# Hymba layer on one core: the entry's first x tile loaded in two parts, weight columns in three groups, six buffers for x

## The chip, the core and the metric

One core of a Trainium2 chip runs the whole layer as one program. The metric is device time in microseconds (us), median of several runs. The engines are TensorE (PE for matmuls, PEld for its weight loads), VectorE (DVE), ScalarE (ACT), GpSimd (POOL) and SyncE (SP), each with its own instruction queue; they meet only at semaphores. DMAs are issued from SP's queue (q1 in the profile) and from ScalarE's (q10).

## The reference, cut to what matters

One layer of a hybrid decoder, for 1024 prompt tokens and 8 x 8 sample tokens with the same weights:

```python
h = _rms_norm(x, attn_norm_g)
z = h @ w_in                       # q | k | v | a | g, from 1024 channels
q, k, v, a, g = jnp.split(z, [...], axis=-1)
attn, k_state, v_state = attend(_rms_norm(q, ...), _rms_norm(k, ...), v)   # three dilated windows
u = a * jax.nn.sigmoid(g)
c = silu(_layer_norm(_causal_depthwise(concat(conv_left, u), conv_w, conv_b), ...))
x = x + concat(attn, c) @ w_out
h = _rms_norm(x, ffn_norm_g)
x = x + (silu(h @ w_gate) * (h @ w_up)) @ w_down
```

The change touches only how the first two lines begin: the load of x, its split for TensorE, and the first product, of the columns a and g of `w_in` for the first 128 convolution channels.

## The kernel before, in words

Activations lie transposed: channels on the 128 partitions, the 1088 tokens (1024 prompt, 64 sample) along the free dimension. x has KT = 8 such tiles of 128 channels, 544 KB each. The tokens are worked on in three blocks, `BLOCKS` = (0, 364), (364, 362), (726, 362). Each fp32 operand of a product is split in a high and a low part of type fp32r, and a product is three matmuls (`mm3`, lines 451 to 453): high by high, high by low, low by high.

The entry, in the order of each queue:

- SP (from line 511) loads the gain `g1s`; x tile 0; of the first two weight pieces (a and g side, n = 0 and 1, 1024 columns: 8 tiles k of 128 columns each) the columns 128 to 1023; x tiles 1, 2 and 3. The x tiles share four buffers `xr`, so tiles 4 to 7 wait until the low part (`x_lo`) and the square (`xsq`) of the tile four before are done. Then it issues two more weight pieces (n = 2, 3) and the constants.
- ScalarE (from line 1258) issues the loads of columns 0 to 127 of both pieces (semaphores `k0_in`), makes their high parts (line 1263), and then for each tile the high part `xh` with the gain as scale (line 1267). After tile 0 come the high parts of the remaining 896 columns of both pieces (`high_rest`, line 1250); after every later tile k the square of tile k - 1 (`x_square`, line 1255; tile 0's goes to `rb`, the others' to the two buffers `xq`).
- VectorE (from line 1682) makes the low part of both pieces' first columns (line 1672), then of each tile k the low part `xl` (line 1684); after tile 0 the low parts of the 896 columns; from k = 2 on, the sum `rb` of the squares takes up tile k - 1's (`add_x_square`, line 1678, semaphore `x_ac`). The seventh addition closes it.
- GpSimd waits until both pieces' low parts and the seventh addition are done, then makes the low parts of pieces 2 and on (line 680).
- TensorE runs 18 products of ones (line 830), waits for the first columns, and then goes tile by tile. For each k it waits for `x_lo`, and at k = 1 for the low parts of the rest of the weights (`w_lo`). A tile is 18 matmuls: three blocks, two sides, three products. In tile k = 6, behind the a side of the third block, it sums the squares over the channels (`x_square_sums`, line 838), and it waits there for the seventh addition:

```python
            for k in range(KT):
                if k == 1:
                    pe.wait_ge(w_lo, 2)
                pe.wait_ge(x_lo, k + 1)
                for g in range(3):
                    for side in range(2):
                        last = ag(0, g, side, k)
                        ...
                        part = {(KT - 2, 2, 0): 0, (KT - 2, 2, 1): 3, (KT - 1, 0, 0): 6}.get((k, g, side))
                        if part is not None:
                            x_square_sums(range(part, part + 3))
```

From the sums come, by VectorE, ScalarE and TensorE in turn, the row factors `rb` with which VectorE scales the products that it takes out of PSUM (`glu_g`, `glu_a`, lines 1712 and 1715). Then the three other column groups c = 1 to 3 of a and g follow, the q, k, v products and attention with the convolution's taps (`uc`, line 1663) between them on VectorE, the output projection and the feed-forward part, a loop. None of that is changed. After column group 0 nothing waits for the entry but through these engines' order.

## Time and profile before

| | us |
|---|---|
| median of 3 runs | 1242.81 (1242.74 to 1242.86) |
| the profiled execution's own time | 1242.85 |
| its span | 1241.0 |
| TensorE busy | 1234.3 (99%) |
| VectorE busy | 851.0 (69%) |
| ScalarE busy | 458.1 (37%) |
| GpSimd busy | 509.0 (41%) |
| granted TensorE clock, mean | 1.0 of full |

Times in rows count from the span's start. A line of a timeline reads: start, duration, engine, line of the kernel, operation, tile written <- tiles read, shape, count, and in brackets how long the engine sat idle before it and who ended that. SPq and ACTq are issues of DMAs. In the DMA view the last number of a line is the time from issue to landing (the median where the count is over one).

### The profile page before, as it was taken

The page shows a single profiled execution, that of the slowest core. Times are in us where ns is not written, and L with a number is a line of the kernel's source. Part 1 is how long each engine was busy: PE and PEld are TensorE (multiplying, and loading weights), DVE is VectorE, ACT ScalarE, POOL GpSimd, SP SyncE. Part 2 cuts the span into 40 slices and gives each one's busy share as a digit, 9 for nine tenths or more (in the row PEclk, how much of TensorE's full clock was granted, in tenths as well). Part 3 has the DMA queues.
Part 4 walks back from the last instruction along what each step waited for, and adds up shares of the span by engine and source line. Part 5 has one row for each costly group of instructions (what it writes and reads, how often), then busy time and mean ns, then how long its engine had stood idle before and what let it go on. Part 6 is the DMA issues. An engine that isn't in the chain of part 4 may idle for free.

```text
span 1241.0 us, 26310 instructions
## 1 busy us (share of the span) xinstructions
PE 1234.3 (99%) x9696; PEld 1181.4 (95%) x9696; DVE 851.0 (69%) x1619; ACT 458.1 (37%) x1042; POOL 509.0 (41%) x429
## 2 busy tenths in 40 slices
PE   9999999999999999999999999999999999999999
PEld 9999988888887899999999999999999999999998
DVE  7699898989987756997554646464655564555546
ACT  7212545545556263443232313141323232232320
POOL 0232532332323035235554646464546455545540
PEclk9999999999999999999999999999999999999999
DMA  7225053434437020015252332324251516120213
GB/s 249 80 56 166 27 182 124 147 99 130 149 115 288 21 67 18 1 35 171 69 169 68 129 104 90 117 77 160 60 176 42 194 34 203 34 68 34 68 43 144
DMA packets 60737, 130.47 MB, mean 105 GB/s; under 512 B 15600, under 2 KB 28400, under 8 KB 60144
## 3 DMA queue, kind: packets, MB, share of 16 engines
q1 hardware_dynamic: 55648, 128.90, 31.6%
q10 hardware_dynamic: 5024, 0.68, 0.3%
q8 instruction: 43, 0.70, 0.2%
q14 instruction: 22, 0.18, 0.1%
HBM read 120.09 MB, written 43.28 MB: 132 GB/s over the span
## 4 chain that ended last, share of the span: by engine, by line
PE 97%; DVE 1%; ACT 1%; DMA 0%; issue 0%; POOL 0%; ACTq 0%; DVEq 0%
PE ps L451 29%; PE ps L452 28%; PE ps L453 28%; PE ps L955 2%; PE ps L924 1%; PE ps L990 1%; PE ps L997 1%; PE ps L974 1%; PE ps L920 1%; PE ps L934 1%; PE ps L902 1%; DVE uc L1663 1%; PE ps L1038 1%; PE ps L946 0%; DMA raw<-in_w_stream 0%
## 5 line engine op out<-in xcount | busy, mean ns | idle before, releaser
L700 POOL TENSOR_TENSOR ring<-rawf,ring 128x512 fp32r<-128x512 f32 x184 | 244.2, 1345 | 254.1 <-ACT ring L1557 246.6
L2151 DVE TENSOR_TENSOR y<-ps,y 128x362 f32<-128x362 f32 (+1 forms) x264 | 141.1, 536 | 116.9 <-PE ps L453 116.9
L1557 ACT ACTIVATE ring<-rawf 128x512 fp32r<-128x512 f32 x180 | 106.5, 623 | 267.4 <-PE ps L453 174.7
L1663 DVE SCALAR_TENSOR_TENSOR uc<-uc,small 128x1024 f32<-128x1024 f32 x240 | 192.4, 863 | 0.3
L451 PE MATMUL ps<-ah,ring 128*128 128x364 f32 (+1 forms) x528 | 172.6, 327 | 0.0
L452 PE MATMUL ps<-al,ring 128*128 128x364 f32 (+1 forms) x528 | 172.4, 327 | 0.0
L453 PE MATMUL ps<-ah,ring 128*128 128x364 f32 (+1 forms) x528 | 172.1, 326 | 0.0
L452 PE MATMUL ps<-ml_a,ring 128*128 128x272 f32 x384 | 110.9, 289 | 0.0
L453 PE MATMUL ps<-mh_a,ring 128*128 128x272 f32 x384 | 110.7, 288 | 0.0
L452 PE MATMUL ps<-ml_c,ring 128*128 128x272 f32 x384 | 110.6, 288 | 0.0
L453 PE MATMUL ps<-mh_c,ring 128*128 128x272 f32 x384 | 110.6, 288 | 0.0
L451 PE MATMUL ps<-mh_c,ring 128*128 128x272 f32 x384 | 110.5, 288 | 0.0
L451 PE MATMUL ps<-mh_a,ring 128*128 128x272 f32 x384 | 110.3, 287 | 0.0
L2132 DVE TENSOR_TENSOR tA<-ps,tA 128x272 f32<-128x272 f32 x80 | 34.3, 438 | 108.2 <-PE ps L453 108.2
L451 PE MATMUL ps<-wq,xh 128*128 128x384 f32 x288 | 101.0, 351 | 0.2 <-DVE wq L1784 0.2
L452 PEld LDWEIGHTS ps<-al,ring 128*128 128x128 f32 x528 | 99.3, 188 | 0.0
L451 PEld LDWEIGHTS ps<-ah,ring 128*128 128x128 f32 x528 | 99.2, 188 | 0.0
L453 PEld LDWEIGHTS ps<-ah,ring 128*128 128x128 f32 x528 | 99.1, 188 | 0.0
L453 PE MATMUL ps<-wq,xl 128*128 128x384 f32 x288 | 96.8, 336 | 0.0
L452 PE MATMUL ps<-wq,xh 128*128 128x384 f32 x288 | 96.8, 336 | 0.0
L737 POOL TENSOR_TENSOR small<-small 128x4 f32<-128x4 f32 x29 | 32.0, 1103 | 149.5 <-DVE small L1740 149.5
L2089 DVE TENSOR_TENSOR al<-sg,ah 128x272 fp32r<-128x272 f32 x88 | 77.5, 924 | 0.4 <-ACT ah L1528 0.2
(230 smaller groups left out, 3258.1 us busy)
## 6 DMA issues: line engine op xcount, KB each, us to landing
rawf<-in_w_ffn SPq DMA_DIRECT2D x132, 256.0 KB, 2.8
raw<-in_w_stream SPq DMA_DIRECT2D x26, 512.0 KB, 4.7
skt<-in_kT_c SPq DMA_DIRECT2D x32, 384.0 KB, 5.2
sv<-in_v_c SPq DMA_DIRECT2D x32, 384.0 KB, 4.9
xr<-in_xT SPq DMA_DIRECT2D x8, 544.0 KB, 5.5
out_yT<-y SPq DMA_DIRECT2D x7, 544.0 KB, 2.7
y<-in_xT SPq DMA_DIRECT2D x1, 3264.0 KB, 15.7
out_nv_p<-vn SPq DMA_DIRECT2D x32, 64.0 KB, 1.7
```

The costliest lines, as they stand in the source:

```text
L451: e.matmul(out, wh, mh_, start=first, stop=False)
L452: e.matmul(out, wh, ml_, start=False, stop=False)
L453: return e.matmul(out, wl, mh_, start=False, stop=last)
L700: pool.tensor_tensor(ring[:, slot, 1, :], src, ring[:, slot, 0, :].bitcast(F32), ALU.subtract).then_inc(fw_lo, 1)
L737: pool.tensor_tensor(r, r, neg_half.broadcast_to([P, 4]), ALU.pow).then_inc(z_rs, 1)
L902: pe.transpose(turned(j), zrows(z)[:, cols], ident[:]).then_inc(z_tr, 1)
L955: last = pe.transpose(bank(4 + h, P, c * P)[0:w, :], tb[:, n % 2, h * HW + c0:h * HW + c0 + w], ident[:])
L1557: act.activation(ring[:, slot_of(j), 0, :], rawf[:, r, :], ACT.Copy).then_inc(fw_hi, 1)
L1663: dve.scalar_tensor_tensor(out=dst, in0=src, scalar=w, in1=dst, op0=ALU.mult, op1=ALU.add).then_inc(s, 1)
L2089: dve.tensor_tensor(act_cols(al, f, th, sub), sg(f, th, sub), act_cols(ah, f, th, sub).bitcast(F32), ALU.subtract).then_inc(gu_lo, 1)
L2132: dve.tensor_tensor(out, a, b, ALU.subtract if name == "C21" else ALU.add).then_inc(s_c, 1)
L2151: dve.tensor_tensor(y[:, oc, b0:b0 + bn], bank(banks[m % len(banks)], bn), y[:, oc, b0:b0 + bn], ALU.add).then_inc(dn_y, 1)
```

## The change

x tile 0 is loaded and split in two parts, columns 0 to 363 (token block 0) and 364 to 1087 (`X0_PARTS`). SP issues the first part before the gain. The columns 128 to 1023 of the first two weight pieces become two groups: 128 to 511 (k = 1 to 3, new semaphores `k1_in`, `k1_hi`, `k1_lo`) and 512 to 1023 (k = 4 to 7). SP waits for the second part of tile 0 before it issues the second group and x tile 2, and for tile 1 before tiles 3 to 5. Tile 1 is issued by ScalarE, behind the first columns of the weights. Two buffers `xr2` are added, so that tiles 0 to 5 each have their own and only tiles 6 and 7 wait for one to come free. ScalarE and VectorE make the high and low parts of tile 0 in two instructions each, of the first group before tile 1 and of the second behind it; the square of tile 0 now follows that second group. TensorE waits for the part of tile 0 that each token block needs, for the first group at k = 1 and for the second at k = 4.

```diff
--- before.py
+++ after.py
@@ -57,6 +57,8 @@
 LN_PARTS = [[(0, 384, 0)], [(0, 384, 384)], [(0, 256, 768), (256, NS, None)]]
 
 NG = KT * len(BLOCKS)
+X0 = BLOCKS[0][1]
+X0_PARTS = [(0, X0), (X0, TOK - X0)]
 SUM_AT = 2
 
 
@@ -269,6 +271,7 @@
         ws3 = place(SK0, "ws3", [P, 3, 2, PC], F32R)
         ws1 = place(AO0, "ws1", [P, 2, PC], F32R)
         xr = place(B0, "xr", [P, 4, TOK])
+        xr2 = place(A0 + 4416, "xr2", [P, 2, TOK])
         xq = place(B0 + 4 * ROW, "xq", [P, 2, TOK])
         rb = place(B0 + 6 * ROW, "rb", [P, TOK])
         glu_g = place(A0, "glu_g", [P, 364])
@@ -372,12 +375,14 @@
 
         g_in, c_in = sem("gain_in"), sem("consts_in")
         x_in = [sem(f"x_in{k}") for k in range(KT)]
+        x0_in = [x_in[0], sem("x_in0_rest")]
         x_hi, x_lo = sem("x_hi"), sem("x_lo")
         xsq, x_ac, x_ss = sem("x_squares"), sem("x_squares_added"), sem("x_square_sums")
         ms_x, rs_x = sem("x_meansq"), sem("x_rstd")
         rb_t, rb_s = sem("rstd_turned"), sem("rstd_rows")
         raw_in = [sem(f"raw_in{i}") for i in range(3)]
         k0_in, k0_hi, k0_lo = [sem("first_k_in0"), sem("first_k_in1")], sem("first_k_hi"), sem("first_k_lo")
+        k1_in, k1_hi, k1_lo = [sem("next_k_in0"), sem("next_k_in1")], sem("next_k_hi"), sem("next_k_lo")
         w_hi, w_lo = sem("w_hi"), sem("w_lo")
         mem_s, zero_s, q_g, t_zero = sem("memsets"), sem("zeroed"), sem("q_gain_scaled"), sem("psum_zeroed")
         ag_mm, ag_ga, ag_sig, ag_aa, ag_u = (sem("ag_mm"), sem("ag_gate"), sem("ag_sigmoid"), sem("ag_a"),
@@ -432,6 +437,14 @@
             w = ws1 if n % 4 == 3 else ws3[:, n % 4]
             return w[:, 0, :], w[:, 1, :]
 
+        def x_raw(k):
+
+            return xr2[:, k - 4, :] if k in (4, 5) else xr[:, k % 4 if k < 4 else k - 6, :]
+
+        def x_done(k):
+
+            return k + len(X0_PARTS)
+
         def raw_of(n):
 
             k, nth = RAW_AT[n]
@@ -508,16 +521,22 @@
                     sp.wait_ge(w_lo, earlier[-1] + 1)
                 sp.dma_start(dst, w_stream[n]).then_inc(s, 16)
 
+            sp.dma_start(xr[:, 0, 0:X0], xT[0, :, 0:X0]).then_inc(x0_in[0], 16)
             sp.dma_start(g1s, g1).then_inc(g_in, 16)
-            for k in range(4):
-                sp.dma_start(xr[:, k, :], xT[k]).then_inc(x_in[k], 16)
-                if k == 0:
-                    for n in range(2):
-                        sp.dma_start(raw[:, n, P:PC], w_stream[n, :, P:PC]).then_inc(raw_in[n], 16)
-            for k in range(4, KT):
-                sp.wait_ge(x_lo, k - 3)
-                sp.wait_ge(xsq, k - 3)
-                sp.dma_start(xr[:, k % 4, :], xT[k]).then_inc(x_in[k], 16)
+            sp.dma_start(xr[:, 0, X0:TOK], xT[0, :, X0:TOK]).then_inc(x0_in[1], 16)
+            for n in range(2):
+                sp.dma_start(raw[:, n, P:4 * P], w_stream[n, :, P:4 * P]).then_inc(k1_in[n], 16)
+            sp.wait_ge(x0_in[1], 16)
+            for n in range(2):
+                sp.dma_start(raw[:, n, 4 * P:PC], w_stream[n, :, 4 * P:PC]).then_inc(raw_in[n], 16)
+            sp.dma_start(x_raw(2), xT[2]).then_inc(x_in[2], 16)
+            sp.wait_ge(x_in[1], 16)
+            for k in range(3, 6):
+                sp.dma_start(x_raw(k), xT[k]).then_inc(x_in[k], 16)
+            for k in range(6, KT):
+                sp.wait_ge(x_lo, x_done(k - 6))
+                sp.wait_ge(xsq, k - 5)
+                sp.dma_start(x_raw(k), xT[k]).then_inc(x_in[k], 16)
             for n in range(2, 4):
                 piece(n)
             for dst, src in ((ident[:], ident_d), (g2s, g2), (qgs, qg), (kgs[:], kg),
@@ -852,9 +871,11 @@
 
             for k in range(KT):
                 if k == 1:
+                    pe.wait_ge(k1_lo, 2)
+                if k == 4:
                     pe.wait_ge(w_lo, 2)
-                pe.wait_ge(x_lo, k + 1)
                 for g in range(3):
+                    pe.wait_ge(x_lo, x_done(k) if k else min(g, 1) + 1)
                     for side in range(2):
                         last = ag(0, g, side, k)
                         if side == 1 and k == KT - 1:
@@ -1244,32 +1265,38 @@
                 act.wait_ge(s, nth)
                 act.activation(cut_to(n)[0], src, ACT.Copy).then_inc(w_hi, 1)
 
-            def high_rest(n):
-
-                act.wait_ge(raw_in[n], 16)
-                act.activation(cut_to(n)[0][:, P:PC], raw[:, n, P:PC], ACT.Copy).then_inc(w_hi, 1)
+            def high_part(n, cols, arrived, done_s):
+
+                act.wait_ge(arrived, 16)
+                act.activation(cut_to(n)[0][:, cols], raw[:, n, cols], ACT.Copy).then_inc(done_s, 1)
 
             def x_square(k):
                 if k >= 3:
                     act.wait_ge(x_ac, k - 2)
-                act.activation(xq[:, k % 2, :] if k else rb[:], xr[:, k % 4, :], ACT.Square).then_inc(xsq, 1)
+                act.activation(xq[:, k % 2, :] if k else rb[:], x_raw(k), ACT.Square).then_inc(xsq, 1)
 
             for n in range(2):
                 act.dma_start(raw[:, n, 0:P], w_stream[n, :, 0:P]).then_inc(k0_in[n], 16)
+            act.dma_start(x_raw(1), xT[1]).then_inc(x_in[1], 16)
             act.wait_ge(zero_s, 1)
             act.activation(small[:, 209:210], zero_c, ACT.Copy)
             for n in range(2):
                 act.wait_ge(k0_in[n], 16)
                 act.activation(cut_to(n)[0][:, 0:P], raw[:, n, 0:P], ACT.Copy).then_inc(k0_hi, 1)
             act.wait_ge(g_in, 16)
-            for k in range(KT):
+            for g, (b0, bn) in enumerate(X0_PARTS):
+                act.wait_ge(x0_in[g], 16)
+                act.activation(xh[:, 0, b0:b0 + bn], xr[:, 0, b0:b0 + bn], ACT.Copy,
+                               scale=g1s[:, 0:1]).then_inc(x_hi, 1)
+            for n in range(2):
+                high_part(n, slice(P, 4 * P), k1_in[n], k1_hi)
+            for k in range(1, KT):
                 act.wait_ge(x_in[k], 16)
-                act.activation(xh[:, k, :], xr[:, k % 4, :], ACT.Copy, scale=g1s[:, k:k + 1]).then_inc(x_hi, 1)
-                if k == 0:
-                    high_rest(0)
-                    high_rest(1)
-                else:
-                    x_square(k - 1)
+                act.activation(xh[:, k, :], x_raw(k), ACT.Copy, scale=g1s[:, k:k + 1]).then_inc(x_hi, 1)
+                if k == 1:
+                    for n in range(2):
+                        high_part(n, slice(4 * P, PC), raw_in[n], w_hi)
+                x_square(k - 1)
             x_square(KT - 1)
             high(2)
             high(3)
@@ -1679,13 +1706,20 @@
 
             for n in range(2):
                 first_low(n, slice(0, P), k0_hi, k0_lo)
-            for k in range(KT):
-                dve.wait_ge(x_hi, k + 1)
-                dve.scalar_tensor_tensor(out=xl[:, k, :], in0=xr[:, k % 4, :], scalar=g1s[:, k:k + 1],
+            for g, (b0, bn) in enumerate(X0_PARTS):
+                dve.wait_ge(x_hi, g + 1)
+                dve.scalar_tensor_tensor(out=xl[:, 0, b0:b0 + bn], in0=xr[:, 0, b0:b0 + bn], scalar=g1s[:, 0:1],
+                                         in1=xh[:, 0, b0:b0 + bn].bitcast(F32), op0=ALU.mult,
+                                         op1=ALU.subtract).then_inc(x_lo, 1)
+            for n in range(2):
+                first_low(n, slice(P, 4 * P), k1_hi, k1_lo)
+            for k in range(1, KT):
+                dve.wait_ge(x_hi, x_done(k))
+                dve.scalar_tensor_tensor(out=xl[:, k, :], in0=x_raw(k), scalar=g1s[:, k:k + 1],
                                          in1=xh[:, k, :].bitcast(F32), op0=ALU.mult, op1=ALU.subtract).then_inc(x_lo, 1)
-                if k == 0:
+                if k == 1:
                     for n in range(2):
-                        first_low(n, slice(P, PC), w_hi, w_lo)
+                        first_low(n, slice(4 * P, PC), w_hi, w_lo)
                 if k >= 2:
                     add_x_square(k - 1)
             add_x_square(KT - 1)
```

## Rows read from the trace of the kernel before

**Rows 1.** Profile page: the span; busy time of each engine.
```profile
span 1241.0 us, 26310 instructions
...
PE 1234.3 (99%) x9696; PEld 1181.4 (95%) x9696; DVE 851.0 (69%) x1619; ACT 458.1 (37%) x1042; POOL 509.0 (41%) x429
```

**Rows 2.** Waits of TensorE, whole span: engine, tile, line <- releaser: total, times, longest.
```profile
PE ps L451 <- DVE xl L1684: 1.3, 1, 1.3
...
PE ps L990 <- ACT pt L1381: 0.6, 1, 0.6
PE ps L451 <- DVE glu_a L1715: 0.3, 1, 0.3
```

**Rows 3.** Timeline of the entry: TensorE.
```profile
1.10 6.04 PE L830 MATMUL ps<-ones_c 128*128 128x128 f32 x36 [1.10 <-POOL uc L672]
...
8.49 0.40 PE L451 MATMUL ps<-xh,ws 128*128 128x364 f32 x1 [1.35 <-DVE xl L1684]
...
11.72 0.19 PEld L451 LDWEIGHTS ps<-xh,ws 128*128 128x128 f32 x1 [0.35 <-issue]
...
29.17 0.72 PE L838 MATMUL ps<-ones_c,rb 128*128 128x1 f32 x6
```

**Rows 4.** Timeline of the entry: ScalarE.
```profile
5.55 0.31 ACT L1263 ACTIVATE ws<-raw 128x128 fp32r<-128x128 f32 x1 [2.18 <-DMA raw<-in_w_stream]
5.77 1.19 ACT L1267 ACTIVATE xh<-xr,small 128x1088 fp32r<-128x1088 f32 x1
6.86 1.77 ACT L1250 ACTIVATE ws<-raw 128x896 fp32r<-128x896 f32 x2
8.99 1.21 ACT L1267 ACTIVATE xh<-xr,small 128x1088 fp32r<-128x1088 f32 x1 [0.36 <-DMA xr<-in_xT]
10.10 1.10 ACT L1255 ACTIVATE rb<-xr 128x1088 f32<-128x1088 f32 x1
11.10 1.19 ACT L1267 ACTIVATE xh<-xr,small 128x1088 fp32r<-128x1088 f32 x1
```

**Rows 5.** Timeline of the entry: VectorE.
```profile
10.26 1.35 DVE L1684 SCALAR_TENSOR_TENSOR xl<-xr,small,xh 128x1088 fp32r<-128x1088 f32 x1
12.33 1.35 DVE L1684 SCALAR_TENSOR_TENSOR xl<-xr,small,xh 128x1088 fp32r<-128x1088 f32 x1 [0.72 <-ACT xh L1267]
...
26.01 2.68 DVE L1678 TENSOR_TENSOR rb<-rb,xq 128x1088 f32<-128x1088 f32 x2
```

**Rows 6.** Timeline of the entry: DMA issues of SP and ScalarE.
```profile
0.74 0.40 SPq L511 DMA_DIRECT2D small<-in_g  x1
0.74 0.90 ACTq L1258 DMA_DIRECT2D raw<-in_w_stream  x2
...
1.20 0.42 SPq L513 DMA_DIRECT2D xr<-in_xT  x1
1.66 0.91 SPq L516 DMA_DIRECT2D raw<-in_w_stream  x2
2.61 1.53 SPq L513 DMA_DIRECT2D xr<-in_xT  x3
```

**Rows 7.** DMA issues in windows between 1.18 and 2.9 us: size, time to landing.
```profile
xr<-in_xT SPq DMA_DIRECT2D x1, 544.0 KB, 4.1
raw<-in_w_stream ACTq DMA_DIRECT2D x1, 64.0 KB, 4.3
...
raw<-in_w_stream SPq DMA_DIRECT2D x1, 448.0 KB, 4.8
...
raw<-in_w_stream SPq DMA_DIRECT2D x1, 448.0 KB, 5.5
...
xr<-in_xT SPq DMA_DIRECT2D x1, 544.0 KB, 6.4
```

**Rows 8.** Timelines further on: GpSimd at 28.9 us, VectorE at 108.3 us.
```profile
28.93 4.70 POOL L680 TENSOR_TENSOR ws<-raw,ws 128x1024 fp32r<-128x1024 f32 x2 [27.42 <-DVE rb L1678]
...
108.31 0.54 DVE L1712 TENSOR_TENSOR glu_g<-ps,rb 128x362 f32<-128x362 f32 x1 [2.29 <-PE ps L453]
```

## The prediction

> **What bounds the kernel now.** I read the page first: TensorE is busy for 1234.3 of 1241.0 us [rows 1], so whatever the entry can give lies in the 6.7 us in which it is not. Then the waits of TensorE, to see how those are spread: 1.3 us at the first product, for the low part of x tile 0, and later 0.6 and 0.3 us [rows 2]. Then the timeline of the entry. The products of ones end at 1.10 + 6.04 = 7.14 us, and the first real matmul starts at 8.49; at 11.72 the weight load shows 0.35 us more, which the view calls issue and which ends 0.11 us after the low part of tile 1 (10.26 + 1.35 = 11.61) [rows 3, 5]. So 1.35 + 0.35 = 1.70 us is the most that this change can win on TensorE; from 11.75 to the sums of squares at 29.17 it doesn't stop.
>
> But a second chain runs close beside it, and TensorE meets it at 29.17. VectorE starts the low part of tile 2 at 12.33, after 0.72 us of idling for ScalarE, and from there does six low parts and seven additions without a gap, until 26.01 + 2.68 = 28.69 [rows 5]. The sums wait for that seventh addition. With the 0.11 us of a handover the sums could have started at 28.80: TensorE reaches them only 0.37 us later. **So a TensorE that starts 1.35 us earlier finds this chain in its way, and the change is worth what it moves the start of the chain, plus 0.37 us.** What starts the chain is the high part of tile 2, which ends at 11.10 + 1.19 = 12.29 [rows 4].
>
> **The change part by part.** The path after it, on ScalarE, with t the landing of the first group's first piece (columns 128 to 511, n = 0):
>
> - In ScalarE's order tile 0's two parts come first, then the first group, two instructions of 384 columns; tile 1's high part; the second group, two of 512; tile 0's square; tile 2's high part. From [rows 4]: two instructions of 896 take 1.77 us, 0.885 each; one of 128 starts 0.22 before the next (5.55 to 5.77). On the line between, 384 columns are 0.44 and 512 are 0.55. High part to square is 1.11 (8.99 to 10.10), square to the next high part 1.00. The landing is seen after some 0.05.
> - Sum: t + 0.05 + 2 x 0.44 + 1.11 + 2 x 0.55 + 1.00 + 1.19 = t + 5.33 is the end of tile 2's high part. It was 12.29. The chain behind it is as long as before: 0.04 to VectorE, then 16.36 (12.33 to 28.69), then 0.11. The sums start at t + 5.33 + 16.51 = t + 21.84, against 29.17. **Gain = 7.33 - t.**
> - The gain thus hangs on t. From issue plus time to landing [rows 6, 7]: tile 0 landed at 1.20 + 4.1 = 5.30, with 4 + 64 + 64 + 544 = 676 KB moved by then; the first rest of the weights at 1.66 + 4.8 = 6.46, with 1124 KB; the second, issued 0.45 later, at 7.6, with 1572 KB; tile 1 at 2.61 + 6.4 = 9.01, with 2116 KB. That is about 390 KB per us throughout: the engines are full and the count of KB ahead decides. Ahead of the first group's first piece are now the 676 KB, its own 192 KB, and as much of tile 1 as ScalarE's queue gets in. The row for that is the second weight piece of 64 KB, on ScalarE's queue at 1.19 while tile 0 went on SP's at 1.20: it landed at 5.49, with the 544 KB and not ahead of them. Both have 128 rows, so the queues seem served in turn, row for row. Tile 1's 128 rows then go beside the rest of tile 0 and the first group, and are all through when the first piece is: 1412 KB, which on the old curve is 6.46 + 288/448 x 1.14 = 7.19. Were none of tile 1 ahead, 868 KB would give 5.80.
> - Against that the first large transfer is issued at 0.74 instead of 1.20, in the place of the gain, 0.46 earlier: 6.73. Rows of 1.5 KB are shorter than any that carried this curve, which may cost a little. I take t = 6.8, nearer to the end with all of tile 1 ahead because the 64 KB row speaks for it. Bounds: 5.3 (868 KB with the head start) to 7.7 (no head start and both first-group pieces, 1604 KB, landing together).
>
> Gain = 7.33 - 6.8 = 0.53 us. What else is added or moved, and what hides it:
>
> - *Start of TensorE.* First weight columns, gain and first part of tile 0 are 318 KB, less than half of what had landed by 5.30; they land by 4.8 at the latest. High part of the last weight piece 0.3, of tile 0's first part about 0.5, low part about 0.6: done by 6.3, under the products of ones, which end at 7.14. The first matmul comes at about 7.15, 1.34 earlier. The second part (about 880 KB with its share of tile 1: 5.8 on the curve, 5.4 with the head start) is split by 7.3, under the first block, which lasts to 8.15. If that cover went, its lateness would only eat TensorE's own lead, which the chain takes anyway.
> - *TensorE up to the sums.* Tile 1's low part ends at t + 0.05 + 0.88 + 1.19 + 0.04 + 1.35 = 10.31; TensorE is there at 7.15 + 3.0 = 10.15 and waits 0.27. Tile 2's ends at 13.52, another wait of about 0.2. Tile 1's start was 17.42 before the sums (11.75 to 29.17), so it reaches them at 10.43 + 0.2 + 17.42 = 28.05 and waits 0.6 us, to 28.64. The 1.70 won at the entry come back as about 1.1 of new waits.
> - *Held transfers.* SP waits for tile 0's second part (5.4) and then issues the second group, tile 2, and after tile 1 (6.7) tiles 3 to 5. On the curve with the head start the second group lands at 7.9 and 8.5, tile 2 at 9.5; ScalarE wants them at 8.8, 9.4 and 10.9. SP's queue holds nothing else then. A reserve of 0.9 us each: priced at 0, and if it is gone each tenth more goes straight into the chain.
> - *Six buffers.* Tiles 6 and 7 used to come at 20.5 and 23.5, with ScalarE waiting for them, but VectorE's run has no gap there. Nothing on the path. The two following weight pieces and the constants are issued earlier, and the pieces' low parts on GpSimd start at 28.93, released by the seventh addition [rows 8]; they shift with it.
> - *VectorE's three added instructions* fall between 5 and 12 us, where it now idles for ScalarE.
> - *Waits added on TensorE* (three per tile for one) are of a semaphore that is already there. 0, bounds 0 to 0.1.
>
> The Trainium skill, on the page "VectorE: DVE Perf Modes", section "The TRN2 errata", speaks against cutting instructions up: each one of VectorE or ScalarE that reads SBUF pays a fixed latency, 224 cycles at 1.2 GHz or 0.19 us for ScalarE, and tiles should have 512 elements or more. By the rows the fixed part between starts is 0.22 - 128 x 0.87/1000 = 0.11 us. Two instructions are added on the path; by the page's figure they would cost 0.15 more in all, and the gain would be 0.38.
>
> The page "DMA: Bandwidth & Descriptors", section "Issuing engines are not separate DMA queues", says that DMAs from ScalarE and SP interleave on the same engines and that a second issuer saves only issue time. The trace agrees (the 64 KB that landed with 544 KB). By it tile 1 on ScalarE's queue is no free transfer: it is what puts t at 6.8 and not near 5.3.
>
> **Does the gain reach the end?** From the sums on, everything is released through TensorE: at 108.31, after VectorE's long stretch of taps, it waits 2.29 us for TensorE [rows 8], so that stretch shifts as a whole. I count the gain in full. The profiled execution took 1242.85, its span 1241.0, the median is 1242.81: 1242.85 - 0.53 = 1242.3, and a median about as much.
>
> **Rivals.**
>
> 1. *Forecast*: VectorE's chain bounds, t from 6.4 to 7.3, 1241.9 to 1242.8. 60%.
> 2. *The entry's gain comes through whole.* If the queues aren't served row for row and the first group lands at 5.3 to 6.2, the chain starts over 1.1 us earlier. For it: SP has the first group issued by 3.0, and the rate is there. Against it: the 64 KB row. The gain is 7.33 - 6.2 = 1.1 to 1.7, where TensorE's own bound takes over: 1241.1 to 1241.7. 13%.
> 3. *Slower: tile 1 on the second queue pushes the first group behind where the whole rest used to be enough.* ScalarE had its 896 columns at 6.46 and 7.6; now it needs the 384 at t before anything else and does tile 1 only after. From t = 7.33 on, the kernel is slower than before; at 7.7, the bound, by 0.37, and a second group that lands 1.2 us late adds up to 0.3: 1242.9 to 1243.5. For it: the small rows, and tile 1's 544 KB ahead. Against it: the head start. 15%.
> 4. *No effect*: the sums move, but a transfer or a chain further on that isn't bound to TensorE takes it back, 1242.8. For it: 69% of VectorE. Against it: [rows 8]. 12%.
>
> **Numbers.** 1242.3. The range leaves out most of case 2 below and of case 3 above: 1241.5 to 1243.0. A difference of 0.2% is 2.5 us, what a measurement of this kernel can tell from none; the most to win is 1.7 and no case loses over 1. Faster by more than that 1%, within it 98%, slower 1%.
>
> **What the profile of the changed kernel would show.** The first matmul of the entry at about 7.15, with no wait for VectorE. ScalarE's first 384-column instruction at 6.85, released by a DMA; tile 2's high part ending near 12.1. Short waits of TensorE at tiles 1 and 2, and a new one of about 0.6 us of the sums (line 838 before) for the seventh addition (`rb`), at 28.6. Wrong would be: no wait at the sums (case 2), a first group that lands after 7.3 (case 3), the sums earlier but the end unchanged (case 4), or a first matmul later than 7.3.

## The result and the profile after

The changed kernel takes 1247.05 us (median of 8 runs, 1244.77 to 1247.94) where the kernel before, measured beside it, took 1242.86: 1.0028 times as long, 95% interval 1.0019 to 1.0038. The forecast was 1242.3, from 1241.5 to 1243.0. The sign was wrong, and the loss is six times the 0.7 us that the worst case of the prediction had.

The profiled execution took 1244.77 us; it is the fastest of the eight. Its page, span and busy times:

```profile
span 1243.0 us, 26318 instructions
...
PE 1235.1 (99%) x9696; PEld 1181.5 (95%) x9696; DVE 852.5 (69%) x1622; ACT 458.1 (37%) x1045; POOL 510.0 (41%) x429
```

TensorE does the same 9696 matmuls; against [rows 1] 1.2 us more of the span is idle and 0.8 us more is counted as busy. The waits of TensorE, against [rows 2] (engine, tile, line <- releaser: total, times, longest):

```profile
PE ps L464 <- DVE xl L1711: 1.9, 1, 1.9
...
PE ps L1011 <- ACT pt L1408: 0.6, 1, 0.6
PE ps L464 <- DVE glu_a L1749: 0.3, 1, 0.3
PE ps L464 <- DVE xl L1718: 0.3, 1, 0.3
...
PE ps L857 <- DVE rb L1705: 0.2, 1, 0.2
```

The timeline of TensorE has the places. It starts at 7.01 (8.49 before, [rows 3]), stands still from 8.3 for the second part of tile 0, and reaches the sums of squares at 31.05, where it was at 29.17:

```profile
7.01 0.43 PE L464 MATMUL ps<-xh,ws 128*128 128x364 f32 x1
...
10.20 0.43 PE L464 MATMUL ps<-xh,ws 128*128 128x362 f32 x1 [1.92 <-DVE xl L1711]
...
16.14 0.43 PE L464 MATMUL ps<-xh,ws 128*128 128x364 f32 x1 [0.32 <-DVE xl L1718]
...
31.05 0.83 PE L857 MATMUL ps<-ones_c,rb 128*128 128x1 f32 x6 [0.21 <-DVE rb L1705]
```

At 31.05 it has been waiting for the seventh addition: VectorE's run bounds, as forecast. What moved is its start. ScalarE, against [rows 4], and then VectorE, against [rows 5]:

```profile
4.13 0.58 ACT L1289 ACTIVATE xh<-xr,small 128x364 fp32r<-128x364 f32 x1
8.24 0.90 ACT L1289 ACTIVATE xh<-xr,small 128x724 fp32r<-128x724 f32 x1 [3.53 <-DMA xr<-in_xT]
9.05 0.92 ACT L1271 ACTIVATE ws<-raw 128x384 fp32r<-128x384 f32 x2
9.88 1.19 ACT L1295 ACTIVATE xh<-xr,small 128x1088 fp32r<-128x1088 f32 x1
10.97 0.62 ACT L1271 ACTIVATE ws<-raw 128x512 fp32r<-128x512 f32 x1
11.97 0.63 ACT L1271 ACTIVATE ws<-raw 128x512 fp32r<-128x512 f32 x1 [0.38 <-DMA raw<-in_w_stream]
12.50 1.10 ACT L1276 ACTIVATE rb<-xr 128x1088 f32<-128x1088 f32 x1
13.51 1.19 ACT L1295 ACTIVATE xh<-xr,small 128x1088 fp32r<-128x1088 f32 x1
...
14.73 1.35 DVE L1718 SCALAR_TENSOR_TENSOR xl<-xr,small,xh 128x1088 fp32r<-128x1088 f32 x1 [1.07 <-ACT xh L1295]
...
28.32 2.68 DVE L1705 TENSOR_TENSOR rb<-rb,xq 128x1088 f32<-128x1088 f32 x2
```

Tile 2's high part ends at 14.70, not 12.29, and VectorE starts its run at 14.73, not 12.33. ScalarE stood idle for 3.53 us before it got the second part of tile 0. That part was issued at 1.66 and landed 6.6 us later (DMA issues and landings, against [rows 6] and [rows 7]):

```profile
0.74 0.40 SPq L524 DMA_DIRECT2D xr<-in_xT  x1
...
1.66 0.43 SPq L526 DMA_DIRECT2D xr<-in_xT  x1
2.14 0.91 SPq L528 DMA_DIRECT2D raw<-in_w_stream  x2
8.24 0.80 SPq L531 DMA_DIRECT2D raw<-in_w_stream  x2
9.08 0.43 SPq L532 DMA_DIRECT2D xr<-in_xT  x1
...
xr<-in_xT SPq DMA_DIRECT2D x1, 362.0 KB, 6.6
...
xr<-in_xT ACTq DMA_DIRECT2D x1, 544.0 KB, 6.7
...
raw<-in_w_stream SPq DMA_DIRECT2D x2, 192.0 KB, 6.6
...
raw<-in_w_stream SPq DMA_DIRECT2D x2, 256.0 KB, 3.0
...
xr<-in_xT SPq DMA_DIRECT2D x1, 544.0 KB, 4.3
```

The last two are the second group and tile 2, issued behind the hold.

At 8.24 us the kernel before had tile 0 and both weight pieces whole. And SP has issued nothing from 3.1 to 8.24: the hold waited for that part.

### The profile page after: what moved, and what is told of

It reads as the page before. It is cut to its first block, busy times and chain, and to the rows that moved or that the text cites. A ratio compares the mean times of both kernels' runs of the same rounds, so it can differ in the third digit from the quotient of the medians.

```text
span 1243.0 us, 26318 instructions
## 1 busy us (share of the span) xinstructions
PE 1235.1 (99%) x9696; PEld 1181.5 (95%) x9696; DVE 852.5 (69%) x1622; ACT 458.1 (37%) x1045; POOL 510.0 (41%) x429
## 4 chain that ended last, share of the span: by engine, by line
PE 95%; DVE 2%; DMA 1%; ACT 1%; issue 1%; POOL 0%; SPq 0%; DVEq 0%; ACTq 0%
PE ps L464 28%; PE ps L465 28%; PE ps L466 28%; PE ps L976 2%; PE ps L945 1%; PE ps L1011 1%; PE ps L1018 1%; PE ps L995 1%; PE ps L941 1%; PE ps L955 1%; PE ps L923 1%; DVE rb L1705 1%; DVE uc L1690 1%; PE ps L1059 1%; DMA xr<-in_xT 1%
```

## The experiments

Theories. **Q**: tile 1 on ScalarE's queue runs beside tile 0's second part and delays it. **H**: the holds on SP make the second group and tile 2 late. **S**: loading tile 0 in two parts is itself slow. Later ones: **E**, transfers that start on an empty queue have slow rows (a row is what goes to one partition, 128 to a transfer); **C** and **P**, on the granted clock.

Each kernel is set against the kernel before as measured beside it, with a median of 1243.36 for 1 to 4, 1243.30 for 5 to 8, 1243.63 for 9 to 12 and 1243.27 for 13 to 16. "Sums" is the start of the first sum of squares (29.17 before), "run" the start of VectorE's run at tile 2's low part (12.33 before), both from the profiled execution. "Low clock" counts the timed runs whose mean granted clock was 0.999 or less. The 95% interval of the ratio to the kernel before includes 1 for 4, 5, 8, 10, 12 and 13, and touches it for 9 and 16.

```
                       median   over before  run     sums    low clock
changed, first time    1247.05   +4.19       14.73   31.05   4 of 8
1  changed again       1246.62   +3.26       15.66   32.00   1 of 7
2  tile 1 on SP        1245.33   +1.97       14.35   30.68   3 of 11
3  no hold             1244.84   +1.48       13.98   30.30   4 of 11
4  both                1244.00   +0.64       13.37   29.69   3 of 11
5  4, tile 0 whole     1243.47   +0.17       13.32   29.65   2 of 11
6  split only          1244.60   +1.30       13.34   30.16   4 of 11
7  changed, 0 whole    1244.55   +1.25       13.94   30.27   4 of 11
8  tile 1 ACT only     1244.04   +0.74       13.26   30.42   1 of 11
9  4, gain first       1244.17   +0.54       13.77   30.10   4 of 11
10 5, gain first       1243.65   +0.02       12.65   28.98   3 of 11
11 waits filled        1247.10   +3.47       15.81   32.14   2 of 6
12 six buffers         1243.72   +0.09       12.60   29.54   0 of 11
13 groups + buffers    1243.14   -0.13       12.78   29.40   0 of 11
14 late start          1246.71   +3.44       16.57   32.89   2 of 7
15 13, one hold        1244.94   +1.67       13.92   30.25   3 of 11
16 13, square later    1244.22   +0.95       12.12   29.18   4 of 11
```

**1. The changed kernel again**, no edit.

> The changed kernel again, unedited, as the control that the others of this call are set against on the same chip. All theories: about 1247.0 us, 3 to 4 us over the kernel before. What it adds: a second profiled execution. If the landing of the second part of x tile 0 (6.6 us after issue in the first profile, where 3.8 was forecast) is a matter of luck, it lands elsewhere this time; if the mechanism is fixed, again past 8 us on the span's clock.

1246.62. The second part landed at 7.5, so late again. But this time tile 2, issued behind the hold at 8.38, took 6.0 us and stopped ScalarE for another 1.52 (its timeline):

```profile
7.54 0.90 ACT L1289 ACTIVATE xh<-xr,small 128x724 fp32r<-128x724 f32 x1 [2.65 <-DMA xr<-in_xT]
...
14.43 1.20 ACT L1295 ACTIVATE xh<-xr,small 128x1088 fp32r<-128x1088 f32 x1 [1.52 <-DMA xr<-in_xT]
```

The lateness is no accident of one run; which of the late transfers costs most varies. The changed kernel and its two relatives that differ on TensorE alone (11 and 14) have sums at 31.05, 32.00, 32.14 and 32.89: 1.9 to 3.7 us late, 2.9 on average. The first profile was the luckiest of four.

**2, 3, 4. Tile 1 on SP; no hold; both.**

```diff
-            act.dma_start(x_raw(1), xT[1]).then_inc(x_in[1], 16)      # 2 and 4
+            sp.dma_start(x_raw(1), xT[1]).then_inc(x_in[1], 16)       # behind the first group
-            sp.wait_ge(x0_in[1], 16)                                  # 3 and 4
-            sp.wait_ge(x_in[1], 16)                                   # 3 and 4
```

> One edit to the changed kernel: x tile 1 is issued by SP behind the first weight group, no longer by ScalarE. Theory Q (two queues): tile 1's 544 KB run row for row beside the second part of tile 0 and delay it; without them 362 KB land at about 5.5 us, the chain of high parts starts over 2 us earlier, and the kernel takes 1242.3 to 1243.0. Theory S (the split itself: rows of 1456 and 2896 bytes move slowly): no difference, 1246 to 1247.5. Theory H (the hold on SP): no difference or little.

> One edit to the changed kernel: both holds on SP are taken away, so the second weight group and tiles 2 to 5 are issued at once (by 6 us). Theory H: the held group and tile 2 land too late and block ScalarE's chain; without the hold the kernel gains 2 us or more. Theory Q: ScalarE idled only 0.4 us for the second group in the changed kernel's profile, so at most 0.4 us is won, about 1246.6. Theory S: as Q.

> Both edits together: x tile 1 from SP behind the first weight group, and no hold. Theory Q: like the edit of the queue alone, within 0.4 us, 1242.0 to 1243.0. Theory H: the gain comes with the hold's removal whether or not tile 1 is on ScalarE's queue. Theory S: 1246 or more, as the split stays.

Tile 1 back on SP wins 1.3 us, no hold 1.8, both together 2.6 of the 3.3. (Over the runs at full clock alone it is 1.1, 1.9 and 2.7.) Neither Q nor H had it alone, and each was wrong on its size: Q gave the queue the whole loss, and gave H 0.4 at most. With tile 1 on SP the second part lands at 6.57 instead of 7.5 to 8.2, in both kernels that have it so. ScalarE in kernel 2, then in kernel 3:

```profile
6.57 0.90 ACT L1289 ACTIVATE xh<-xr,small 128x724 fp32r<-128x724 f32 x1 [1.83 <-DMA xr<-in_xT]
...
13.11 1.21 ACT L1295 ACTIVATE xh<-xr,small 128x1088 fp32r<-128x1088 f32 x1 [0.38 <-DMA xr<-in_xT]
```

```profile
7.99 0.90 ACT L1287 ACTIVATE xh<-xr,small 128x724 fp32r<-128x724 f32 x1 [3.20 <-DMA xr<-in_xT]
8.79 0.92 ACT L1269 ACTIVATE ws<-raw 128x384 fp32r<-128x384 f32 x2
9.62 1.19 ACT L1293 ACTIVATE xh<-xr,small 128x1088 fp32r<-128x1088 f32 x1
10.71 1.14 ACT L1269 ACTIVATE ws<-raw 128x512 fp32r<-128x512 f32 x2
11.75 1.10 ACT L1274 ACTIVATE rb<-xr 128x1088 f32<-128x1088 f32 x1
12.76 1.19 ACT L1293 ACTIVATE xh<-xr,small 128x1088 fp32r<-128x1088 f32 x1
```

In kernel 3 the second part is as late as in the changed kernel, but behind it ScalarE never waits again. Still, 6.57 is 1.2 us later than the forecast's 5.4, with nothing beside it on the other queue.

**5, 7. Tile 0 loaded whole**, in kernel 4 and in the changed kernel.

```diff
-            sp.dma_start(xr[:, 0, 0:X0], xT[0, :, 0:X0]).then_inc(x0_in[0], 16)
+            sp.dma_start(x_raw(0), xT[0]).then_inc(x0_in[0], 16)
-            sp.dma_start(xr[:, 0, X0:TOK], xT[0, :, X0:TOK]).then_inc(x0_in[1], 16)
```

> The version with tile 1 on SP and no hold, and tile 0 loaded whole (one DMA of 544 KB at 0.74, ahead of the gain); ScalarE and VectorE still make its parts in two instructions. Theory S (a second transfer out of tile 0 starts with slow rows, and that is what the split costs): tile 0 lands at 4.9 to 5.3, the first group at about 6.5, ScalarE never idles over 0.5 us behind it, and the kernel is 0.5 to 1.2 us faster than before. Rival theory (early transfers are slow whatever their shape): tile 0 lands past 6 us and the time stays 0.3 to 0.9 over before, as with the split.

> The changed kernel (tile 1 on ScalarE's queue, both holds kept) with tile 0 loaded whole, as the one edit; the first hold waits for the whole tile. Theory S: most of the loss is gone, tile 0 lands at about 5.6 to 6 beside tile 1, 0 to 1 us over before. Theory Q and H (queue and hold carry the loss on their own): 2 us or more over before.

Tile 0 now lands at about 5.0 in both, and the time falls by 0.5 us (5 against 4) and by some 2 us (7 against 1, each over the kernel before as measured beside it). With 1.25 us over before, 7 lies between S (0 to 1) and Q and H (2 or more). In 5 the gain stays away all the same: tile 1, issued at 2.60, lands 6.3 us later and holds ScalarE up for 0.97. So the slowness moved to the next transfer, which S didn't say.

**6. The split alone, and 8, tile 1 on ScalarE's queue alone**, each on the kernel before.

```diff
+                    for g, (b0, bn) in enumerate(X0_PARTS):                                     # 6
+                        sp.dma_start(xr[:, 0, b0:b0 + bn], xT[0, :, b0:b0 + bn])...
-            for k in range(4):                                                                  # 8
+            for k in (0, 2, 3):
...
+            act.dma_start(xr[:, 1, :], xT[1]).then_inc(x_in[1], 16)
```

> The kernel before, with tile 0 in two parts (load, high and low part, TensorE's wait) and nothing else of the change: gain first, 896 columns in one group, four buffers, tile 1 on SP. Theory S: the second part lands at 6.3 to 6.8 instead of 5.3, the chain of high parts is about 1 us later, 1.0 to 1.5 us slower than before. Rival: 0.1 to 0.3 us slower, the price of the added instructions.

> The kernel before, with x tile 1 issued by ScalarE behind the first weight columns, and nothing else. Theory Q: tile 1's rows run beside tile 0's and the 896 columns'; tile 0 lands about 1 us later (6.3), the 896 columns at 7.9 and 9.0; ScalarE's chain starts 1 us later; 0.7 to 1.5 us slower. Theory S: the extra lateness on two queues came from the split's short rows; then tile 0 lands at 5.5 at most and the time is within 0.4 us of before.

6 is 1.3 us slower, as S had it, but not by S's way: both parts land by 1.66 + 3.7 = 5.4. What is late is the first weight piece behind them, at 7.5 instead of 6.5, in ScalarE's timeline:

```profile
7.51 0.95 ACT L1257 ACTIVATE ws<-raw 128x896 fp32r<-128x896 f32 x1 [1.23 <-DMA raw<-in_w_stream]
```

So S, in the form that the second part's own shape is slow, falls. 8 costs 0.7: tile 0 stays at 5.4, where Q had 6.3, but the weight pieces come 1.2 and 1.5 us later than before. Q is right on the kernel before too as to the weight pieces, at the low end of its size; the median alone would not show it, as its interval includes 1.

**9, 10. The gain first**, in 4 and in 5: the lines of the gain and of tile 0's first load change places.

> The version with tile 1 on SP and no hold, tile 0 still split, but with the gain issued first, as in the kernel before, so that both parts of tile 0 stand next to each other in SP's queue. Theory E (rows are slow where a transfer starts with nothing queued ahead of it, so small transfers put first leave the next one to start on an empty queue): the second part lands at 5.3 to 5.6, as in the kernel before with the split alone, not at 6.6; the chain starts 0.5 us earlier; 0.2 to 0.7 faster than the same version with the gain second (1244.0). Rival (the total of slow rows in the first 5 us is a matter of how many transfers are issued there): no difference beyond 0.2.

> The version with tile 0 whole, tile 1 on SP, no hold, with the gain first. Nearest to the kernel before: what is left of the change is the weight columns in three groups, six buffers and the two-part high and low. If what the whole tile at 0.74 won is its 0.46 us: tile 0 lands at 5.3, tile 1 at 8.9, 0.0 to 0.5 slower than with the gain second (1243.5). Rival (tile 1, queued behind three groups, bounds either way): within 0.2 of it.

In 9 the second part lands at 5.6, as E had it, but tile 1 then takes 6.3 us and stops ScalarE for 1.19, and the median doesn't move (+0.54 against +0.64). E's landing was right and its gain wrong. 10 has the earliest sums of all, 28.98, with two runs at 1242.64 and 1242.66, below every one of the 28 runs of the kernel before beside it; the expectation of a loss was wrong. Its median is no better than before, as three runs have the low clock (below), 1244.34 to 1245.02; the eight at full clock have a median of 1243.28, against 1243.62 for the kernel before's.

**11. TensorE's waits filled, and 14, TensorE started late**, both on the changed kernel.

```diff
+                    for _ in range(8 if (k, g) == (0, 1) else 2 if (k, g) == (2, 0) else 0):    # 11
+                        pe.matmul(bank(7, P), ones_c[:], ones_c[:], start=True, stop=True)
-                    pe.wait_ge(x_lo, x_done(k) if k else min(g, 1) + 1)                         # 14
+                    pe.wait_ge(x_lo, x_done(k) if k else 2)
```

> The changed kernel with ten more products of ones on TensorE: eight ahead of the second token block of tile 0 (1.9 us of wait in the changed kernel) and two ahead of tile 2; they cost about 0.34 us each where no wait covers them. Theory C (TensorE's idling at the entry is what lets the granted clock fall to half for a stretch of 3.4 us in some runs, 1.7 us each time): mean clock 1.0 in all runs, none of 0.999, and the top of the spread of the changed kernel (1247.2 to 1248.3) is gone; the median falls by 0.3 to 1. Rival: the spread is that of the transfers alone; as many runs at 0.999 as before, median as the changed kernel's, 1246.6 to 1247.1.

> The changed kernel with one edit on TensorE: it waits for both parts of tile 0 before its first token block, so its first matmul is at about 9.5 to 10.2 instead of 7.0. VectorE's chain decides the time of the sums, so these stay where they are or move by at most 1 us. Theory P: no run at 0.999 (15 runs of the changed kernel had 4). Rival: a quarter of the runs at 0.999. On both, the median stays at 1246.5 to 1247.5, as the lateness is that of the landings; much lower would mean that the clock made a part of the loss that I have put down to them.

Neither moves the median: 3.4 us over before, as the changed kernel. TensorE's early start is worth nothing and costs nothing there. And both have two runs at 0.999. In 14 the first matmul is at 10.11, so P falls (the changed kernel itself had five low runs in its 15, not four). 11 filled the first wait, but TensorE still idled 1.09 us ahead of tile 2, so C falls only for the idling that was filled, and on six runs.

**12. Six buffers alone.**

```diff
+                if k >= 6:
+                    sp.wait_ge(x_lo, k - 5)
+                    sp.wait_ge(xsq, k - 5)
+                sp.dma_start(x_raw(k), xT[k]).then_inc(x_in[k], 16)
```

> The kernel before with six buffers for x and nothing else: tiles 4 and 5 are issued right behind tile 3. The prediction put it at nothing, as VectorE's run has no gap where ScalarE waits for tiles 6 and 7: within 0.2 us of before. Rival (two more tiles in the queue early push something that the chain needs): 0.3 us or more slower. By theory E tile 4, which in the kernel before started on an empty queue at 12.3 us with seven us of slow rows, has none.

+0.09 us: nothing, as forecast. E's sentence on tile 4 came true as well: issued at 4.40, behind six other large transfers, it had no slow row; in the kernel before, issued at 11.28 on an empty queue, its slow rows took 7.1 us over the usual.

**13, 15, 16. Groups and buffers alone; with one hold; with the square of tile 0 later.**

```diff
-X0_PARTS = [(0, X0), (X0, TOK - X0)]                          # 13: kernel 10, tile 0 undivided
+X0_PARTS = [(0, TOK)]
+            sp.wait_ge(x_in[0], 16)                           # 15: ahead of the second group
-                x_square(k - 1)                               # 16
+                if k == 2:
+                    x_square(0)
+                if k >= 2:
+                    x_square(k - 1)
```

> The kernel before with the weight columns in three groups and six buffers, and nothing else of the change: gain first, tile 0 whole in load, high and low part, tile 1 on SP, no hold. TensorE's first matmul is again at about 8.5. Theory P (runs with a stretch at half clock come with a first matmul at 7.0 to 7.6; kernels that start at 8.5 have had 3 such runs in 112): none or one run of 11 at 0.999; sums of squares 0.2 to 0.4 earlier than before; median 1243.1 to 1243.5 beside 1243.4 to 1243.6 before. Rival (those runs come with the groups or the number of transfers, not with TensorE's start): 2 to 4 of 11 at 0.999, as in the version with tile 0 in two parts for ScalarE and VectorE.

> As the version with groups only, with one hold: SP waits for tile 0 before it issues the second group. Tile 1 is already issued ahead of the hold, so the queue isn't empty when the wait ends, at 5.5 (tile 1's rows run until 8). Theory H (a hold costs by letting the queues run dry, so that the transfer behind it starts on an empty queue with slow rows): no cost here, within 0.2 us of groups only. Rival (a hold costs by its own lateness): 0.3 to 1 us slower.

> As groups only, with the square of tile 0 behind tile 2's high part instead of ahead of it. By the chain the prediction named (tile 2's high part starts VectorE's run of 16.4 us, which ends at the sums), tile 2's high part comes 1.0 us earlier, VectorE then waits some 0.75 us for the square of tile 1: 0.2 to 0.4 us earlier sums than groups only, as far as TensorE is not the bound itself. If TensorE is the bound by then, no difference.

13 is as fast as the kernel before (ratio 0.9998, 0.9989 to 1.0007). In its profile tile 0 landed at 5.9, 0.5 later than in the profile of the kernel before, and TensorE reached the sums without a wait: nothing to win showed.

15 isolates a hold. It costs 1.8 us in the median against 13, though tile 1 was in the queue when SP was released at 5.33. ScalarE in 15 (first two rows) and the landings of its second group (issued at 5.3 and 5.7):

```profile
8.88 0.62 ACT L1270 ACTIVATE ws<-raw 128x512 fp32r<-128x512 f32 x1
11.15 0.63 ACT L1270 ACTIVATE ws<-raw 128x512 fp32r<-128x512 f32 x1 [1.66 <-DMA raw<-in_w_stream]
...
raw<-in_w_stream SPq DMA_DIRECT2D x1, 256.0 KB, 3.1
raw<-in_w_stream SPq DMA_DIRECT2D x2, 256.0 KB, 4.3
```

The second of these lines is the median of both pieces; the second piece alone took 5.4 us. Without the hold (13) ScalarE does both without waiting:

```profile
9.51 1.14 ACT L1269 ACTIVATE ws<-raw 128x512 fp32r<-128x512 f32 x2
```

So a hold costs even where the queue behind it isn't empty. H in the form that only an empty queue hurts falls, and the rival, right in sign, had at most 1 us.

In 16, tile 2's high part and VectorE's run start 0.66 us earlier than in 13, but TensorE itself reaches the sums at 29.18 and doesn't wait there: the sum's place isn't decided by the run any more. The median is 1.1 us worse than 13's, and four runs have the low clock; the seven at full clock have a median of 1243.37, within 0.25 of 13's 1243.14, so that most of the 1.1 us is the clock.

## Why the prediction was wrong

**What stood.** The chain: in all twelve profiles in which TensorE waits at the sums for the run and ScalarE doesn't stop it midway (the changed one and 1 to 5, 7, 9 to 11, 14, 15), the sums start 16.32 to 16.34 us after the run, over a range of run starts from 12.65 to 16.57; the sum had 16.47 (16.36 + 0.11). TensorE's first matmul came at 7.01 for 7.15 (the 318 KB ahead of it add up to 314, which changes nothing). ScalarE's instructions measured 0.83 for two of 384 columns (0.88 in the sum), 1.09 for a high part (1.11), 1.01 for the square (1.00). The shift of the sums is the shift of the end: +1.88 and +2.0 us. Six buffers cost nothing. "Gain = where the run starts" was the right account. (The 0.05 us from a landing to ScalarE's start, for which the sum had no row, is 0.02 in the traces: tile 0's second part lands at 8.22 and ScalarE starts at 8.24.)

**The page on fixed costs.** By the figure taken from the Trainium skill, page "VectorE: DVE Perf Modes", section "The TRN2 errata", two added ScalarE instructions would, by the prediction's estimate, have cost 0.15 us more than the rows' price. The measured 0.83 for two of them is below the rows' price of 0.88; the measurement decides, and none of the loss is there.

**The step that failed is the landing times**, t first. I took one rate, 390 KB per us "throughout", from the kernel before, and gave every new transfer its place on that curve less 0.46 us. The rate holds there only from 5.3 us on: the 676 KB up to then had taken 3.0 us from tile 0's first row, at 2.33, and that slow stretch stood in the curve as a fixed start. The change put other transfers into such a stretch.

- t, the landing of the first group's first piece: forecast 6.8 with bounds 5.3 to 7.7, measured 8.7 (2.14 + 6.6), and 8.1 in the second profile. By the prediction's own sum, gain = 7.33 - t, this term alone makes a loss of 1.4 us out of the 1.88 in the first profile, and 0.7 out of 2.83 in the second. The rest is late landings behind it, in the next three items.

- Tile 0's second part: forecast 5.4, measured 7.5 to 8.2. A reserve of 0.8 us was named, and its loss was said to cost only TensorE's lead. That was an error of reasoning: ScalarE takes its instructions in order, so a late second part delays everything behind it, the first group and tile 1 included. The sum began at t, but in the trace ScalarE reaches the first group only at 9.05, 0.3 us after its landing, because it had waited for the part before.
- The second group: forecast 7.9 and 8.5, measured 10.9 and 11.9. Tile 2: forecast 9.5, measured 13.4 (9.08 + 4.3), 14.4 in the second profile. The hold was priced at 0 because the curve with the head start gave it 0.9 us of reserve. But the second group waited for the late part, then 2.7 and 3.3 us for its own landing. (Tile 2 at 9.5 was misread as well: the old curve less 0.46 gives 9.9.) Experiment 3 puts the holds at 1.8 us, 15 at 1.8 for one alone.
- Tile 1 beside tile 0: 1.3 us by experiment 2, 0.7 by 8. The row-for-row reading of the 64 KB row was right on the sharing (the page "DMA: Bandwidth & Descriptors" of the Trainium skill, section "Issuing engines are not separate DMA queues", says the same), and the rows bear it out in the kernel before, where tile 0's rows begin from 2.33 to 4.74 and those of the 64 KB from 2.84 to 4.93. The second part was charged its share of tile 1 too, but at the curve's rate, which put it at 5.4.

**Why the curve didn't hold.** The same stretch in both kernels (busy times of the engines in two stretches; the last two columns are the share of the DMA engines that was busy, and GB/s), the kernel before and then the changed one:

```profile
2.50:5.50 3.00, 3.00 (x19) 3.00 (x18) 0.29 (x1) 0.86 (x3) 0.00 (x0) 1.00 0.86 317
5.50:8.50 3.00, 1.65 (x16) 1.49 (x14) 1.80 (x3) 2.95 (x4) 0.00 (x0) 1.00 1.03 421
```

```profile
2.50:5.50 3.00, 3.00 (x18) 3.00 (x17) 1.18 (x3) 2.16 (x5) 0.00 (x0) 1.00 0.88 221
5.50:8.50 3.00, 2.78 (x22) 2.47 (x20) 0.00 (x0) 0.26 (x1) 0.00 (x0) 1.00 0.76 282
```

From 2.5 to 5.5 the engines are busy for the same share (0.88 and 0.86) but move 221 GB/s instead of 317: the packets last longer. Of tile 0's second part in the changed kernel, whose rows usually take 115 ns, 22 of 128 took up to 1347 ns, 9.0 us in excess in all. I looked at every transfer of 182 to 544 KB issued in the first 12 us of all 18 profiles, by the time between its issue and its first row, and summed what its slow rows took beyond the usual for their size:

```
issue to first row   transfers   excess of slow rows, us: median   least to most
under 1.4 us            27                               4.7        2.2 to 9.8
1.4 to 2 us             23                               5.4        0.0 to 14.1
2 to 3 us               34                               1.7        0.0 to 7.9
3 to 4 us               27                               0.3        0.0 to 3.9
4 to 6 us               52                               0.0        0.0 to 2.6
over 6 us               16                               0.1        0.0 to 2.9
```

The excess is shared by 16 DMA engines, in shares that the traces don't give, and a landing waits for the last row. In the kernel before, tile 0 goes through that once and everything queued behind it is reached 2.7 to 5.8 us after its issue, almost without slow rows. The change shortens this lead in three ways: 182 KB instead of 544 KB in front, so that the second part is reached 1.2 us after its issue; a second queue that is emptied in parallel; and two holds, each of which starts the count anew. Three interventions bear it out, and none of them changes a transfer's place in its queue. Taking the holds away (3 against 1) takes the second group's excess from 4.9 to 1.1 us; adding one (15 against 13) takes it from 0.5 to 5.4; issuing tile 4 earlier (12) takes its from 7.1 to 0. It also explains why the split, the order of the gain and tile 1's place each moved the slowness to another transfer rather than removing it. A rival that the same rows can answer is that rows are slow while an engine is issuing further transfers. Among the rows that began within 0.5 us of an issue, 22% of those under 2 us behind their own transfer's issue were slow (over one and a half times the usual), and 1% of those over 5 us behind it; so it isn't issuing as such. What was not told apart is the time since the issue and the amount queued ahead, as these grow together. Nor do the traces show why early rows are slow.

**Rivals.** Rival 3 had the sign, and its sentence on the second queue is half of Q. But its bound, t = 7.7 and a loss of 0.37 to 0.7 us, came from the same curve. The rest of the loss had no rival: none of the four said that the holds could cost more than the 0.3 us that rival 3 had for a second group 1.2 us late; it was 3.0 and 3.4 late. Its sign did show: the first group landed after 7.3. The bounds of a term that isn't in the trace (a held transfer's landing) should have come from a transfer that starts behind a wait. The kernel before has four, tiles 4 to 7, which took 3.5 to 5.9 us. From the hold's end as forecast, 5.4, and 0.8 for the issues ahead, that gives tile 2 at 9.7 to 12.1, against the 10.9 at which ScalarE wanted it: no reserve to price at 0.

**From the profile to the median.** The sums of the changed kernel and of its relatives 11 and 14 are 2.9 us late on average over four profiles, and the medians 3.3 to 4.2 over (3.0 to 3.6 over the runs at full clock alone). Part of the rest is the granted clock. In the 119 runs of the kernel before that stand beside the experiments, three had a mean below 1.0; in the changed kernel and its edits other than 12 and 13, 44 of 149. Where a profile caught one, in experiment 10, it is a stretch shortly behind the sums (busy times in three stretches; the third column from the right is the granted clock, 1.0 being 2.4 GHz and 0.5 being 1.2):

```profile
27.00:31.50 4.50, 4.29 (x31) 4.00 (x29) 1.82 (x2) 2.39 (x3) 2.34 (x2) 1.00 0.19 22
31.50:35.50 4.00, 4.00 (x20) 3.92 (x19) 1.27 (x4) 0.21 (x1) 2.33 (x2) 0.57 0.56 159
35.50:45.00 9.50, 9.13 (x58) 8.86 (x56) 6.35 (x9) 6.02 (x9) 4.64 (x2) 1.00 0.24 79
```

TensorE was busy without a gap in the stretch itself and almost so ahead of it; the clock fell during the third group of sums, 3.0 us after the start of the first (2.9 in the profile of 8, the other one that caught it). Against the kernel before, the same matmuls are 0.2 us ahead at the sums and 1.5 behind from 35.5 on: 1.7 us for one such stretch. With 44 of 149 that is 0.5 us in the mean, if the runs without a profile have the same stretch, which their mean of 0.999 fits. Its cause is open. It isn't TensorE's early start (14), nor the idling that 11 filled; 12 and 13 had none, 16 had four, which differs from 13 only in the order of two instructions of ScalarE (none against four of eleven can still be chance).

## What to carry to other kernels

Where an engine runs a list of instructions in order, a reserve belongs to the whole list: ask of each landing what stands behind the instruction that waits for it, and start the sum at the earliest one that can be late. A long backlog in a DMA queue was worth keeping here: issue early and in the order of need, and don't hold transfers back to clear the way for another unless its whole landing time, counted from the end of the hold, fits. A rate read off a trace holds for the stretch that it was read from; a change at the start of a kernel moves into another one. When a start is limited by an unrelated chain that ends 0.4 us behind (here the squares), an earlier first matmul buys nothing.

## What the runs showed of the hardware

- A transfer's rows are often slow when they are reached within about 3 us of its issue: a row of 4352 bytes that usually takes 168 ns took up to 1995 ns (tile 1 in experiment 9), in 27 of 27 transfers reached within 1.4 us, and hardly in those reached after 4 us (a median excess of 0.0 to 0.1 us per transfer).
- Two queues were served row by row where both had rows to move: rows of the 512-byte and of the 4352-byte transfer began side by side from 2.84 to 4.74 us in the kernel before, and behind a 512-byte row the next one most often began some 165 ns later, about the time of one 4352-byte row (168 ns).
- A granted clock of half (1.2 GHz) for 3.4 us, from 31.9 and 33.4 us in the two profiles that caught it, 1.7 us lost each; a mean clock of 0.999 that fits it in 44 of 149 runs of kernels that differ from the one before by a few DMAs and waits at the entry, and in 3 of 119 of that one.
- The median of the kernel before itself was 1242.86 beside the changed kernel and 1243.27 to 1243.63 beside the experiments, with single runs up to 1244.72: differences under 0.5 us between kernels measured at different times were not read.
